# One decoder step on one core: window-value matmuls ahead of the key transposes, state-space input matmuls on zero-padded 128-row operands, and give-backs of the experts' results in pairs

## The chip, the cores and the metric

The kernel runs on one core of a Trainium2 chip. Its time is the device time of one execution in microseconds (us); the times shown are of three runs. The engines are TensorE (PE: matmuls and transposes), VectorE (DVE), ScalarE (ACT), GpSimd (POOL) and SyncE (SP, which here issues DMAs). They run side by side and are ordered by semaphores only.

## The reference, cut to what matters

One layer of a hybrid decoder runs for a prompt of 256 tokens and for 8 sequences of 8 new tokens with 2048 past positions. All arithmetic is in float32.

```
h = rms_norm(x); q, kv, gates, u_ssm, u_g, v_g = split(h @ w_in)
A = gated sum of compressed, top-16 selected and sliding-window attention   (16 heads, 4 KV heads)
B = s5_mixer(u_ssm)      # 32 groups of 16 channels, 64 complex states a group:
      x_re = einsum('btgc,gnc->btgn', ug, bb_re);  x_im = einsum('btgc,gnc->btgn', ug, bb_im)
      h = scan(h * a + x);  y = Re(C h) + D u;  y = gelu(y);  y = y * sigmoid(y @ glu_w + glu_b)
C = gmlp_mixer(u_g, v_g)
x = x + concat(rms_norm(A), rms_norm(B), rms_norm(C)) @ w_out
x = x + moe(rms_norm(x))   # top-1 of 4 groups, top-2 of its 4 experts:
      hid = silu(x @ w1[e]) * (x @ w3[e]);  y += (hid * gate[e]) @ w2[e]
```

## The kernel before

The program is a row of phases, each a block in which every engine has its own program; a new block starts when all engines are through the last. Products that need float32 precision on the fast path split both operands into a high and a low part and make three matmuls (`matmul_split`, lines 157 to 161); the attention and state-space phases use plain float32 matmuls, which the trace records as two matmul records each.

**Sample attention** (`phase_sample_attention`, line 1065) runs over the 8 sequences b; `step` (line 1179) is one iteration for TensorE and the loop has seven of them, with the last outside (`more` is False). TensorE computes the selected logits of b, transposes the window probabilities ("w0", "w1": tile `win_logits`), transposes the window and selected keys of b+1 ("wk0" to "k7"; `win_k_rows`, `sel_k_rows`), makes the first logits of b+1 (`first_logits`), multiplies window probabilities with window values (lines 1203 to 1208), transposes the selected probabilities "p0" to "p4" (`sel_logits`) and multiplies them with the values (loop at line 1214, one matmul for each of 16 pages; line 1220). In that loop, at page 12, the compressed probabilities of b+1 are transposed ("c", `cmp_logits`). Transposes go to two PSUM banks in turn; who copies each out stands in lists (lines 1014 to 1017): ScalarE takes w0, w1, the keys, p1 and p3; VectorE takes p0, p2, p4 and c. ScalarE's order in `step` is: w0, w1, ten key copies, the exponential of the selected logits (line 1419, semaphore `exp_s`), the two exponentials of the first logits of b+1, p1, p3. VectorE copies p0, p2 and p4 before it scales the compressed probabilities (line 1303, semaphore `pc_ready`) and copies "c". The keys of b+1 and the values of b are loaded by SyncE and GpSimd, half of the pages each; values wait for `pages_used`, keys for counts of transposes.

**State space** (`phase_s5`, line 1463). The state of one group pair fills 128 partitions, 16 such tiles. VectorE derives the coefficients by a chain of short operations (lines 1643 to 1680), TensorE transposes the input matrix (`bx`) and VectorE copies the result to `BT` (line 1699) and that of the output matrix to `CT` (line 1701). Then 32 input matmuls (line 1536) make the input of every state tile, real and imaginary: each contracts the 32 partitions of its group pair only, so four in a row lie in different rows of the array. They use four PSUM banks in turn; even ones are copied out by VectorE (line 1737, after the powers of lines 1704 to 1733), odd ones by ScalarE (line 1581). The recurrence follows on VectorE for the prompt and on GpSimd for the samples, then the corrections `fix` (line 1613), the last quarter of them on GpSimd with its own scratch tile `fp`.

**Experts** (`phase_moe`, line 2241). Tokens are packed in work items of up to 128 tokens of one expert group; this input makes four items. An item has 48 chunks of weights (1 MB each, ring of four): SyncE loads, ScalarE makes the high part, VectorE the low part, TensorE makes 12 matmuls of 512 columns. The order of matrices is w1(0), w3(0), w1(1), w2(0), w3(1), w1(2), w2(1) and so on, four chunks each. In chunk n ScalarE and VectorE split chunk n+3; ScalarE may start once TensorE is through chunk n-1 (`free`), and VectorE takes the split before any other work of chunk n. The result of item w-1 is given back to the tokens during item w: 12 units (`give_back`, line 2335, two matmuls into bank u mod 2 of `B`), each followed by VectorE's addition (`add_back`, line 2475); unit u waits for the addition of unit u-2. `BACK_AT` (line 2237) says before which chunk a unit stands. At chunk `PLACES_AT` TensorE transposes the placement matrix D, VectorE copies it and makes the next D (lines 2465, 2468), and a chunk later TensorE makes the next token ids (line 2325) and VectorE converts them. At chunks `turn_at` (the first is 10) the hidden rows are transposed into `B` (line 2390).

## Time and profile before

| | |
|---|---|
| runs (us) | 1984.99, 1974.87, 1972.33; median 1974.87 |
| the profiled execution | time 1984.99 us, span 1983.3 us |
| TensorE busy | 1626.7 us, 82% of the span |
| VectorE busy | 1198.1 us, 60% |
| ScalarE busy | 809.8 us, 41% |
| GpSimd busy | 271.6 us, 14% |
| mean granted TensorE clock | 0.884 of full speed |
| sample attention | about 680 to 927 us |
| state space | about 932 to 1105 us |
| experts | about 1329 us to the end |

The span runs from the first to the last instruction of one profiled execution; the time beside it is what that execution took on the device. Busy times leave out waits, register work and the issuing of DMAs. The granted clock is 1.0 at 2.4 GHz and 0.5 at 1.2 GHz. Times in the rows are microseconds from the start of the span unless ns is written. A line number such as L154 can be that of a helper.

### The profile page before, as it was taken

Reading aid. Unit: us, or ns where it says so; the run is one execution under the profiler, and the core shown is the slowest. Engines: PE = TensorE matmul, PEld = TensorE weight load, DVE = VectorE, ACT = ScalarE, POOL = GpSimd, SP = SyncE. Lnnn points to the kernel's source line nnn. Section 1 sums busy time; section 2 is a strip of 40 time slices with the busy share of each in tenths; the row PEclk is TensorE's granted clock in tenths of the full one; section 3 lists DMA queues with packets and bytes.
Section 4 is the critical chain, followed back from the end, with each engine's and each line's share of the span. In section 5 each row is a group of like instructions: output and inputs, shape, how many; then the busy total and the mean of one; then the engine's idle time right before and its main releaser. Section 6 shows DMA issues by size and latency. Waiting matters only on the chain. (4 is left out here: it accounts for less than half of the span.)

```text
span 1983.3 us, 25904 instructions
## 1 busy us (share of the span) xinstructions
PE 1626.7 (82%) x8192; PEld 1282.2 (65%) x8192; DVE 1198.1 (60%) x1680; ACT 809.8 (41%) x997; POOL 271.6 (14%) x351
## 2 busy tenths in 40 slices
PE   4899999999789889985303489668999999999998
PEld 3899996555577656663101267556787787787785
DVE  4233333664334455565897643466788788888888
ACT  4222222444335333341100432215666567576575
POOL 1000004442200245541332000010000000000000
PEclk9899999999757799997555589858999999999999
DMA  5844469998243477762000274126898898898896
GB/s 162 216 133 145 147 138 165 174 152 130 60 124 115 100 164 187 183 156 60 0 0 3 93 215 160 42 100 234 320 369 311 316 371 318 314 374 308 311 375 254
DMA packets 325410, 371.74 MB, mean 187 GB/s; under 512 B 193845, under 2 KB 227922, under 8 KB 314850
## 3 DMA queue, kind: packets, MB, share of 16 engines
q1 hardware_dynamic: 309650, 327.71, 54.3%
q0 software_dynamic: 14544, 43.01, 9.4%
q8 instruction: 29, 0.48, 0.1%
q10 hardware_dynamic: 1152, 0.26, 0.1%
q14 instruction: 35, 0.29, 0.1%
HBM read 362.84 MB, written 19.47 MB: 193 GB/s over the span
## 5 line engine op out<-in xcount | busy, mean ns | idle before, releaser
L154 DVE TENSOR_TENSOR w_low<-w_raw,w_high 128x2048 fp32r<-128x2048 f32 x212 | 485.0, 2291 | 144.0 <-ACT w_high L150 143.1
L150 ACT CAST w_high<-w_raw 128x2048 fp32r<-128x2048 f32 x212 | 404.3, 1911 | 233.4 <-PE ex_A L161 94.9
L159 PE MATMUL ex_A<-w_high,ex_XT_high 128*128 128x512 f32 x512 | 205.2, 401 | 0.0
L160 PE MATMUL ex_A<-w_low,ex_XT_high 128*128 128x512 f32 x512 | 203.7, 398 | 0.0
L161 PE MATMUL ex_A<-w_high,ex_XT 128*128 128x512 f32 x512 | 203.7, 398 | 0.0
L159 PE MATMUL proj_acc<-w_in_high,hT_high 128*128 128x296 f32 x448 | 135.5, 302 | 14.0 <-DVE w_in_low L154 14.0
L446 POOL DMA_DIRECT2D cmp_pages<-in_cache_kv_cmp x128 | 87.4, 687 | 384.6 <-issue 384.6
L160 PE MATMUL proj_acc<-w_in_low,hT_high 128*128 128x296 f32 x448 | 135.5, 302 | 0.0
L161 PE MATMUL proj_acc<-w_in_high,hT_low 128*128 128x296 f32 x448 | 135.0, 301 | 0.0
L569 PE MATMUL cmp_zps<-cmp_xT,cmp_w1s 128*128 128x512 f32 (+1 forms) x288 | 119.2, 569 | 10.3 <-DVE cmp_xT L623 6.7
L154 DVE TENSOR_TENSOR w_in_low<-w_in_slot,w_in_high 128x1184 fp32r<-128x1184 f32 x56 | 76.5, 1390 | 80.8 <-ACT w_in_high L150 80.8
L161 PEld LDWEIGHTS ex_A<-w_high,ex_XT 128*128 128x128 f32 x512 | 97.1, 190 | 23.4
L159 PEld LDWEIGHTS ex_A<-w_high,ex_XT_high 128*128 128x128 f32 x512 | 97.1, 190 | 23.0
L160 PEld LDWEIGHTS ex_A<-w_low,ex_XT_high 128*128 128x128 f32 x512 | 97.2, 190 | 22.7
L159 PE MATMUL ex_Y<-w_high,ex_hT_high 128*128 128x512 f32 x256 | 104.3, 407 | 0.0
L161 PE MATMUL ex_Y<-w_high,ex_hT 128*128 128x512 f32 x256 | 101.7, 397 | 0.0
L160 PE MATMUL ex_Y<-w_low,ex_hT_high 128*128 128x512 f32 x256 | 101.6, 397 | 0.0
L150 ACT CAST w_in_high<-w_in_slot 128x1184 fp32r<-128x1184 f32 x56 | 64.8, 1182 | 86.5 <-PE proj_acc L341 58.8
L569 PEld LDWEIGHTS cmp_zps<-cmp_xT,cmp_w1s 128*128 128x128 f32 x288 | 52.8, 198 | 68.8 <-issue 53.8
L159 PEld LDWEIGHTS proj_acc<-w_in_high,hT_high 128*128 128x128 f32 x448 | 85.5, 191 | 14.5 <-DVE w_in_low L154 14.5
L1547 PE MATMUL s_yps<-s_H,s_CT 128*32 128x320 f32 x64 | 9.3, 740 | 103.3 <-DVEq L1769 103.3
L161 PEld LDWEIGHTS proj_acc<-w_in_high,hT_low 128*128 128x128 f32 x448 | 85.8, 192 | 0.0
(518 smaller groups left out, 3061.7 us busy)
## 6 DMA issues: line engine op xcount, KB each, us to landing
w_raw<-in_expert_w SPq DMA_DIRECT2D x196, 1024.0 KB, 5.4
w_in_slot<-in_w_in SPq DMA_DIRECT2D x56, 592.0 KB, 4.9
cmp_pages<-in_cache_kv_cmp POOLq DMA_DIRECT2D x128, 128.0 KB, 7.9
cmp_pages<-in_cache_kv_cmp SPq DMA_DIRECT2D x128, 128.0 KB, 6.7
w_raw<-in_w_out SPq DMA_DIRECT2D x16, 1024.0 KB, 6.3
sel_k_rows<-in_cache_kv_sel POOLq DMA_DIRECT2D x64, 128.0 KB, 3.5
sel_k_rows<-in_cache_kv_sel SPq DMA_DIRECT2D x64, 128.0 KB, 3.5
sel_v_rows<-in_cache_kv_sel SPq DMA_DIRECT2D x64, 128.0 KB, 3.6
```

Of the source, the lines that this page charges most:

```text
L150: return copy(high.bitcast(F32R), x)
L154: return dve.tensor_tensor(low.bitcast(F32R), x, high, ALU.subtract)
L159: pe.matmul(out, r(a_high), r(b_high), start=start, stop=False)
L160: pe.matmul(out, r(a_high), r(b_low), start=False, stop=False)
L161: return pe.matmul(out, r(a_low), r(b_high), start=False, stop=stop)
L446: eng.dma_start(view(m.cmp_pages[u][(j % 2) * 64:(j % 2) * 64 + 64, j // 2, r2 * HD:], (P, 8), (1, HD)), page[r2]).then_inc(m.cmp_pages_in ...
L569: mm = pe.matmul(view(zps[:, kv, :], (q.hb, NKV), (16, q.tiles), (1, 16)), m.w1[:, kv, rp, :], mov, start=(rp == 0), stop=(rp == 7))
L1547: mm = pe.matmul(yps[r0:r0 + 32, i // 4, :T], CT[:, ri, i // 4, r0:r0 + 32], H[:, ri, i, :], start=(ri == 0), stop=(ri == 1))
```

## The change

In sample attention TensorE's program is reordered: the window-value matmuls come before the key transposes and first logits of the next sequence, and "c" is transposed ahead of the value loop, which then waits for all of "p0" to "p4" before its first matmul. The programs of the other engines stay. In the state-space phase `BT` gets a block of its own for each of the 16 tiles, cleared by GpSimd, of which only the 32 rows of the group pair are filled, by four copies instead of one; the 32 input matmuls contract all 128 partitions. GpSimd's scratch tile is dropped and `BT` serves in its place. In the experts' phase the 12 give-back units stand in pairs ahead of chunks 2 to 7, and the placement work moves from chunks 14 and 15 to 8 and 9; the waits of the hidden transposes are adapted.

```diff
--- before.py
+++ after.py
@@ -1195,28 +1195,27 @@
                 pe.wait_ge(exp_w, b + 1)
                 turn(g, "w0", [(Lw[:, t * P:t * P + P], P) for t in range(3)])
                 turn(g, "w1", [(Lw[:, 3 * P:4 * P], P), (Lw[:, 4 * P:4 * P + NTS], NTS)])
-                if more:
-                    turn_keys(b + 1, g)
-                    pe.wait_ge(sel_read, b + 1)
-                    first_logits(b + 1, g)
-
                 arrived(b, wv_in, 2)
                 g.wait_stored(pe, stored, "w1")
                 pe.wait_ge(o_done, b + 1)
                 for t in range(4):
                     pe.matmul(O[:, KVW:], pTw[:, t * P:(t + 1) * P], wvrows[:, t, :], start=(t == 0), stop=False)
                 pe.matmul(O[:, KVW:], pTw[:NTS, 4 * P:], new_v(2), start=False, stop=True).then_inc(wrows_used, 1)
+                if more:
+                    turn_keys(b + 1, g)
+                    pe.wait_ge(sel_read, b + 1)
+                    first_logits(b + 1, g)
 
                 pe.wait_ge(exp_s, b + 1)
                 for n, (lo, hi) in enumerate(((0, 4), (4, 8), (8, 12), (12, 15), (15, 17))):
                     turn(g, f"p{n}", [(Ls[:, t * P:t * P + w], w) for t, w in ((t, P if t < NPG else NTS) for t in range(lo, hi))])
+                if more:
+                    pe.wait_ge(pc_ready, b + 2)
+                    turn(g, "c", [(Lc[:], NC_S)])
                 arrived(b, v_in, NPG // 2)
+                g.wait_stored(pe, stored, "p4")
+                g.wait_stored(pe, stored, "p3")
                 for t in range(NPG):
-                    if t % 4 == 0 or t == 15:
-                        g.wait_stored(pe, stored, f"p{(t + 1) // 4}")
-                    if more and t == 12:
-                        pe.wait_ge(pc_ready, b + 2)
-                        turn(g, "c", [(Lc[:], NC_S)])
                     mm = pe.matmul(O[:, :KVW], pT[:, t * P:(t + 1) * P], vrows[:, t, :], start=(t == 0), stop=False)
                 mm.then_inc(pages_used, 1)
                 pe.matmul(O[:, :KVW], pT[:NTS, NPG * P:], new_v(1), start=False, stop=True).then_inc(o_ready, 1)
@@ -1471,14 +1470,14 @@
         bb, bx = sb("s5_bb", [P, 3, ST, SC]), sb("s5_bx", [P, 2, ST, 2, SC])
         cx = sb("s5_cx", [P, 2, 4, 2, SN])
 
-        BT, CT = sb("s5_BT", [P, 2, 4, P]), sb("s5_CT", [P, 2, 4, P])
+        BT, CT = sb("s5_BT", [P, 2, ST, P]), sb("s5_CT", [P, 2, 4, P])
         uT, H = sb("s5_uT", [P, 4, T]), sb("s5_H", [P, 2, ST, T])
         h0 = sb("s5_h0", [P, 2, NB, ST])
         a2, ai2 = sb("s5_a_re", [P, 2, ST]), sb("s5_a_im_signed", [P, 2, ST])
         t1, t2 = sb("s5_t1", [P, 2, ST, CH]), sb("s5_t2", [P, 2, ST, CH])
         q1, q2 = sb("s5_q1", [P, 2, ST, NB]), sb("s5_q2", [P, 2, ST, NB])
         pw, carry = sb("s5_powers", [P, 2, ST, CH]), sb("s5_carry", [P, 2, ST, CH])
-        fx, fp = sb("s5_fix", [P, 2, 4, (CH - 1) * CH]), sb("s5_fix_pool", [P, 2, 4, (CH - 1) * CH])
+        fx = sb("s5_fix", [P, 2, 4, (CH - 1) * CH])
         jump, jump_i = sb("s5_jump_re", [P, 4, 2, ST]), sb("s5_jump_im_signed", [P, 4, 2, ST])
         endp, ends, endrow = sb("s5_end_p", [P, 2, ST]), sb("s5_end_s", [P, 2, NB, ST]), sb("s5_end_rows", [P, 3, P])
         y, yg, sg = sb("s5_y", [P, 4, T]), sb("s5_yg", [P, 4, T]), sb("s5_sig", [P, 4, T])
@@ -1489,7 +1488,7 @@
         bx_ready, turned, stored, x_made, x_stored = n_("bx_ready"), n_("turned"), n_("stored"), n_("x_made"), (n_("x_stored_v"), n_("x_stored_a"))
         init, pool_step, fixed, fixed_last, s_done = n_("sample_ready"), n_("pool_step"), n_("fixed"), n_("fixed_last"), n_("sample_done")
         y_made, y_ready, gelu, z_made, sig, sq_ready = n_("y_made"), n_("y_ready"), n_("gelu"), n_("z_made"), n_("sig"), n_("sq_ready")
-        n_ready, n_high, carried = n_("norm_ready"), n_("norm_high"), n_("carried")
+        n_ready, n_high, carried, zeroed = n_("norm_ready"), n_("norm_high"), n_("carried"), n_("zeroed")
         sum_made, rms, ends_ready, ends_turned, ends_stored = n_("sum_made"), n_("rms"), n_("ends_ready"), n_("ends_turned"), n_("ends_stored")
         block = ctx.enter_context(nc.Block())
         AR, AI = m.feat[:, FEAT_AT["ssm_a_re"][0]:][:, :ST], m.feat[:, FEAT_AT["ssm_a_im"][0]:][:, :ST]
@@ -1532,8 +1531,7 @@
                 ri, i = divmod(j, ST)
                 if j >= 4:
                     pe.wait_ge(x_stored[j % 2], j // 2 - 1)
-                r = slice(i % 4 * 32, i % 4 * 32 + 32)
-                pe.matmul(tps[:, j % 4, :T], BT[r, ri, i // 4, :], uT[r, i // 4, :], start=True, stop=True).then_inc(x_made, 1)
+                pe.matmul(tps[:, j % 4, :T], BT[:, ri, i, :], uT[:, i // 4, :], start=True, stop=True).then_inc(x_made, 1)
 
             pe.wait_ge(s_done, 1)
             for i in range(ST):
@@ -1626,13 +1624,14 @@
         @block.gpsimd
         def _(pool):
             c = Chain(pool, pool_step)
+            pool.memset(BT[:], 0.0).then_inc(zeroed, 1)
             pool.wait_ge(init, 1)
             for j in range(1, NS):
                 recur(pool, c, at_s(j), at_s(j - 1), NB, q1[:], q2[:], a2[:, 0, :], ai2[:, 0, :])
             c.link(pool.tensor_copy(ends[:], view(H[:, 0, 0, 2 * P + (NS - 1) * NB:], (ST * T, 2), (1, NB), (T, ST))))
             pool.sem_inc(s_done, 1)
             pool.wait_ge(carried, 1)
-            fix(pool, c, fp, 3)
+            fix(pool, c, BT, 3)
             pool.sem_inc(fixed_last, 1)
 
         @block.vector
@@ -1696,7 +1695,11 @@
                 elif n == 3:
                     c = dve.tensor_copy(view(h0[:, 0, 0, :], (1, 2 * P)), tps[:, 3, :2 * P])
                 elif n < 6:
-                    c = dve.tensor_copy(view(BT[:, n % 2, 0, :], (1, 512)), tps[:, n % 4, :])
+                    if n == 4:
+                        dve.wait_ge(zeroed, 1)
+                    for r in range(4):
+                        rows = slice(r * 32, r * 32 + 32)
+                        c = dve.tensor_copy(view(BT[rows, n % 2, r, :], (4 * P, 4), (1, P)), view(tps[rows, n % 4, :], (P, 4), (1, P)))
                 else:
                     c = dve.tensor_copy(view(CT[:, n % 2, 0, :], (1, 512)), tps[:, n % 4, :])
                 c.then_inc(stored, 1)
@@ -2234,8 +2237,8 @@
             v.link(ts(slot, slot, -1.0, None, ALU.add))
 
 
-BACK_AT = {n: u for u, n in enumerate((1, 2, 3, 4, 5, 6, 7, 8, 9, 11, 12, 13))}
-PLACES_AT = 14
+BACK_AT = {n: (2 * n - 4, 2 * n - 3) for n in range(2, 8)}
+PLACES_AT = 8
 
 
 def phase_moe(nc, m, io):
@@ -2360,13 +2363,10 @@
                         pe.wait_ge(silu if mat == "w1" else gated, w * NE + e)
                     for c in range(4):
                         n = 4 * q + c
-                        if n in BACK_AT:
-                            u = BACK_AT[n]
+                        for u in BACK_AT.get(n, ()):
                             if u == 0:
                                 pe.wait_ge(y_low, w * 4 + 4)
                                 pe.wait_ge(g_ready, w + 1)
-                            if u == 10:
-                                pe.wait_ge(h_low, w * NE + 1)
                             if u >= 2:
                                 pe.wait_ge(added, w * 12 + (u - 1))
                             give_back(u, B[:, u % 2, :]).then_inc(back, 1)
@@ -2382,8 +2382,6 @@
                             f_ = turn_at.index(n)
                             pe.wait_ge(gated, w * NE + (f_ + 1))
                             if f_ == 0:
-                                pe.wait_ge(added, w * 12 + 9)
-                            if f_ == 1:
                                 pe.wait_ge(DT_ready, w + 1)
                                 pe.wait_ge(id_ready, w + 2)
                             for f in range(4):
@@ -2493,8 +2491,7 @@
                     if n + AHEAD >= RING:
                         split(w, n + AHEAD)
                     mat, e = order[n // 4]
-                    if n in BACK_AT:
-                        u = BACK_AT[n]
+                    for u in BACK_AT.get(n, ()):
                         dve.wait_ge(back, w * 12 + (u + 1))
                         add_back(u, B[:, u % 2, :], added)
                     if n == PLACES_AT:
```

## Rows read from the trace of the kernel before

**Rows 1.** Busy us by stretch: length, PE, PEld, DVE, ACT, POOL; clock, DMA share, GB/s.
```profile
708.00:924.00 216.00, 192.16 (x1064) 131.18 (x1062) 120.25 (x390) 76.18 (x149) 97.20 (x130) 0.98 0.67 159
932.00:1105.00 173.00, 45.84 (x201) 25.19 (x201) 139.46 (x264) 16.84 (x32) 50.72 (x44) 0.54 0.00 1
1351.00:1984.00 633.00, 599.72 (x2607) 476.28 (x2606) 518.60 (x344) 408.86 (x264) 4.63 (x8) 0.98 0.89 322
```

**Rows 2.** Timeline, TensorE, one attention step: start, us, operation, out, in, count, [idle before].
```profile
790.94 1.09 PE L1140 MATMUL sa_tps<-cpack,win_k_rows 128*128 128x128 f32 x8 [0.35 <-ACT win_pT L1266]
...
798.92 1.99 PE L1207 MATMUL sa_O<-win_v_rows,win_pT 128*128 128x256 f32 x8
...
801.48 1.09 PE L1140 MATMUL sa_tps<-cpack,sel_logits 128*128 128x128 f32 x8
...
804.63 5.35 PE L1220 MATMUL sa_O<-sel_v_rows,sel_pT 128*128 128x256 f32 x24
```

**Rows 3.** Timelines, ScalarE and VectorE, same step: end of line 1419's exponential; line 1303.
```profile
799.89 0.19 ACT L1419 ACTIVATION_READ_ACCUMULATOR sel_logits<-sel_logits,sa_neg_max 128x1 f32 x1
...
805.48 0.28 DVE L1303 TENSOR_SCALAR cmp_logits<-cmp_logits,sa_rden 128x127 f32<-128x127 f32 x1
```

**Rows 4.** Timeline, TensorE, keys of step 0, and window values of the last step.
```profile
706.74 6.42 PE L1140 MATMUL sa_tps<-cpack,sel_k_rows 128*128 128x128 f32 x32 [5.73 <-DMA sel_k_rows<-in_cache_kv_sel]
...
903.95 1.97 PE L1207 MATMUL sa_O<-win_v_rows,win_pT 128*128 128x256 f32 x8 [0.87 <-ACT win_pT L1266]
```

**Rows 5.** Timeline, VectorE: four operations on 32 partitions each; first copy of BT.
```profile
813.10 1.22 DVE L1372 SCALAR_TENSOR_TENSOR sa_out<-sa_O,sa_fac,sa_cmp_out 32x64 f32<-32x64 f32 x4
...
943.37 0.69 DVE L1699 COPY s_BT<-s_tps 128x512 f32<-128x512 f32 x1
```

**Rows 6.** Timeline, TensorE: the first three groups of input matmuls, of eight.
```profile
946.67 0.82 PE L1536 MATMUL s_tps<-s_uT,s_BT 32*128 32x320 f32 x8 [0.78 <-DVE s_CT L1701]
954.87 1.84 PE L1536 MATMUL s_tps<-s_uT,s_BT 32*128 32x320 f32 x8 [7.38 <-DVE s_H L1737]
956.89 1.83 PE L1536 MATMUL s_tps<-s_uT,s_BT 32*128 32x320 f32 x8 [0.18 <-DVE s_H L1737]
```

**Rows 7.** Line 1562, the GLU matmuls: ns min/median/max, first and last start.
```profile
L1562 PE MATMUL s_yps<-s_yg,s_glu_w x32: 432/433/873, 1082.6 to 1092.8; 128*128 128x320 f32 x32
```

**Rows 8.** Line 978's memset (ns), and timelines of GpSimd and VectorE at 1331 us.
```profile
L978 POOL MEMSET pa_q_padded<- x1: 3512/3512/3512, 534.3 to 534.3; 128x4096 f32 x1
...
1331.08 1.82 POOL L2282 MEMSET ex_y<- 128x2048 f32 x1
...
1331.20 2.04 DVE L2468 TENSOR_SCALAR ex_D<-cpack,ex_slot 128x128 f32<-128x128 f32 x3
```

**Rows 9.** Waits of TensorE, experts: us in total, times, longest.
```profile
PE ex_B L2338 <- DVE ex_gate L2491: 8.2, 3, 2.8
PE ex_B L2376 <- DVE proj L2478: 6.9, 4, 1.7
PE ex_B L2390 <- DVE proj L2478: 6.9, 4, 1.7
```

**Rows 10.** Timelines, TensorE, then VectorE, experts, item 1, chunks 8 to 14.
```profile
1533.19 0.39 PE L2338 MATMUL ex_B<-ex_y_high,ex_DT 128*128 128x512 f32 x1
...
1536.44 0.40 PE L2338 MATMUL ex_B<-ex_y_high,ex_DT 128*64 128x512 f32 x1
...
1541.59 0.66 PE L2390 MATMUL ex_B<-cpack,ex_hid 128*128 128x128 f32 x4 [1.72 <-DVE proj L2478]
...
1538.65 2.29 DVE L154 TENSOR_TENSOR w_low<-w_raw,w_high 128x2048 fp32r<-128x2048 f32 x1 [0.21 <-ACT w_high L150]
1540.86 0.68 DVE L2478 TENSOR_TENSOR proj<-ex_B,proj 64x512 f32<-64x512 f32 x1
...
1556.81 2.29 DVE L154 TENSOR_TENSOR w_low<-w_raw,w_high 128x2048 fp32r<-128x2048 f32 x1 [0.29 <-ACT w_high L150]
...
1559.61 0.68 DVE L2468 TENSOR_SCALAR ex_D<-cpack,ex_slot 128x128 f32<-128x128 f32 x3
```

## The prediction, made before the change was run

> **What bounds the kernel now.** I read the page of the profile first (shares by engine, the 40 slices, the costliest groups), then busy times by stretch for the three phases that the change touches, then for each of them who waited for whom, and last the timelines engine by engine. The page shows TensorE busy for 82% of the span, so the question for each phase is whether TensorE is what ends it. The busy times by stretch [rows 1] answer it: in sample attention TensorE is busy 192 of 216 us, in the experts' phase 600 of 633 us, both at a granted clock near full speed (2.4 GHz). Whatever makes TensorE stand still there, or makes it do more, is paid in full. The state-space phase is the reverse: VectorE is busy 139 of 173 us, TensorE 46, mostly at half clock (1.2 GHz), and the phase is a chain of VectorE steps with one stretch in which TensorE feeds it. No DMA enters these sums: expert weights move at 322 GB/s in the third stretch, and TensorE stands there for VectorE, not for weights [rows 9].
>
> **Part A, sample attention.** Two things move in TensorE's order; the copy engines keep theirs.
>
> (1) The window-value matmuls (lines 1203 to 1208) go ahead of the key transposes. They now stand right behind the transposes of their own probabilities and must wait until ScalarE has copied "w1". The last step of the loop already has this order, since it turns no keys: TensorE waits 0.87 us there [rows 4], against 0.35 us before the first key transpose in the other steps [rows 2]. The matmuls take 801.48 - 798.92 = 2.56 us [rows 2]. So the keys start 0.87 - 0.35 + 2.56 = 3.1 us later, and with them ScalarE's ten key copies and, queued behind them on ScalarE, the exponential of the selected logits, which ended at 800.08 [rows 3]; it will end near 803.2. Until now these 2.56 us of matmuls covered just that exponential. TensorE finds nothing in their place: it ends the first logits at 798.92 + 3.1 = 802.0, waits for 803.2, and starts the transposes "p0" there instead of at 801.48, +1.7 us.
>
> (2) The transpose "c" leaves the value loop (it stood at tile 12, long after its data were ready) and stands ahead of it, with the waits for "p3" and "p4". The data of "c" are ready when VectorE has scaled them, behind its copy of "p4": 805.48 + 0.28 = 805.76 [rows 3], now +1.7 = 807.5. With 0.1 for the transpose the value matmuls start at 807.6 instead of 804.63 [rows 2], +3.0, and lose the 0.1 of "c" inside the loop. A step becomes 2.9 us longer.
>
> This holds for six steps. In step 0 TensorE stood 5.73 us waiting for the DMA of the first keys [rows 4]; the 2.56 us of window matmuls fall into that wait, so this step pays only the wait for "c", less what starting earlier gives: I take 0.5. The last step has order (1) already and gets the waits for "p3" and "p4" alone, 0.7. **A = 6 x 2.9 + 0.5 + 0.7 = 18.6 us.** Bounds: if the scaling of "c" were early, (1) alone costs 1.7 x 6 = 10; if two more waits per step bring the clock down for a stretch in some steps, up to 25. The transfers of later steps have no less time than before, since the period grows.
>
> **Part B, state space.** Three costs in one chain, then none.
>
> (1) GpSimd now clears BT (128x4096) as the phase opens. The same memset took 3.51 us [rows 8]. At the start of the experts' phase three short tensor_scalar of VectorE took 2.04 us together, ending just after GpSimd's memset that ended at 1332.90 [rows 8]: they stood still behind it. In the state-space phase VectorE's first tensor_scalar (line 1646) comes a few tenths after the phase opens, on the chain, so I charge 3.0 us; the lower bound is 0, if these small operations slip through. (The Trainium skill, SBUF — State Buffer, section Who interferes with whom, calls the shared port pair an exclusive lock that a tensor_scalar in a 2-port mode contends for and that is held for a whole instruction. By that rule the charge is the same, and rows 8 agree.)
>
> (2) Two copies of BT become eight of a quarter of the partitions each. One has 512 elements per partition, as before, so it takes the same 0.69 us [rows 5]: rows by partitions do not divide the time. Copies that start at different partitions follow with a gap: four of 32 partitions take 1.22 us, 0.31 apart for 0.28 each [rows 5]. Eight at 0.72 are 5.8 us. Now it is from 943.37 to the first matmul at 946.67 [rows 5, 6] for four copies; it becomes 5.8 + 1.4 (the two CT copies) = 7.2, +3.9. VectorE's powers and state copies are queued behind, and everything shifts with them.
>
> (3) The 32 input matmuls lose their row tiles. Now four with 32 rows each share the array: the first four (8 records) are through in 0.82 us at full clock [rows 6]. At half clock a group of four comes every 956.89 - 954.87 = 2.02 us, eight groups in all. With all 128 rows they run one behind another. Price of one: 256 columns take 2 x 5.35/24 = 0.446 us at full clock [rows 2], 320 columns 0.557, at half clock 1.1. The first four run while VectorE is still at its powers and cost nothing, as today (TensorE stands 7.38 us after them [rows 6]). The other 28 take 14.1 us today. At full clock they take 15.6, at half 31. Which? The GLU matmuls of this phase, 128x320 and back to back, start at half clock and go over to full: records of 873 ns at first, 432 in the median [rows 7]. I take four at half and 24 at full: 17.2 us, +3.1. (The Trainium skill, TensorE: Matmul & The Clock Gate, section Part 3: Packing small matmuls, reports 3.07 times the rate from four row tiles. That speaks against this edit; by that factor four serial matmuls of 2.2 us would replace 0.73, which rows 6 allow, and the sum stays, since today's groups are paced by copies and clock.)
>
> **B = 3.0 + 3.9 + 3.1 = 10.0 us.** Bounds: without the block and with full clock at once 5; at half clock throughout 24. Using BT as the scratch of GpSimd's fix changes no operation: 0.
>
> **Part C, experts.** Twelve units of "give back" (two matmuls, then an addition by VectorE) were spread one to a chunk over chunks 1 to 13; now they come in pairs in chunks 2 to 7, and D's transposes, token ids follow at 8 and 9. Prices: a chunk with a unit takes 1536.44 - 1533.19 = 3.25 us for 14 equal matmuls [rows 10], so a unit is 0.46 and a chunk alone 2.79. The order on VectorE decides. In chunk n it first splits the weights of chunk n+3, which ScalarE can start only when chunk n-1 is done, and only then adds. From the start of chunk 9 (1536.44) that split starts at 1538.65, the addition lies at 1540.86 to 1541.54, and TensorE goes on at 1541.59 [rows 10]: the first bank comes back 5.15 us after the chunk's start, the second 0.6 later. One unit per chunk has two chunks' time for that (6.5 us). A pair has one, and it is 0.93 + 2.79 = 3.72 us long. So TensorE will wait about 1.5 us in a chunk; the long chunk then lets VectorE catch up, and the next pair waits little. I lay the six chunks out one after the other with these prices, VectorE's leftover work at the item's start (chunk 2 finds it busy) and ScalarE's silu: waits of 2.3 at chunk 3, 2.1 at 5, 1.6 at 7. Then at chunk 8 D's transposes wait 0.4 for the last two additions, and at chunk 9 the ids wait for the new D, which is ready 2.2 + (1560.29 - 1556.81) = 5.7 us after chunk 8 starts [rows 10], while TensorE gets there after 3.8: 1.9. Together 8.3 us.
>
> Removed: the wait before the first unit, 2.8 us in three items [rows 9] (it moves behind chunk 1, which takes 2.79, and is gone); the waits at chunks 10 and 14, 1.7 each in every item [rows 9], 1.9 from matmul to matmul. At chunk 10 TensorE also waits for the token ids now, but these are ready before it arrives. Items 1 to 3: 8.3 - 2.8 - 3.8 = +1.7; item 0, without the first wait, 7.7 - 3.8 = +3.9. **C = 3 x 1.7 + 3.9 = 9.0 us.** Bounds: 0, if VectorE keeps pace better than laid out; 18, if the longer waits bring the clock down for a stretch in most items.
>
> **Sum.** 18.6 + 10.0 + 9.0 = 37.6 us. The profiled execution has a span of 1983.3 us and took 1984.99; it would become 2022.6. It is the slowest of the three runs shown, 10.1 above their median, so against the median of 1974.87 the forecast is 2012.5 us.
>
> **Rivals.** *R1, not slower.* VectorE's additions come back in time, so pairs cost TensorE no wait. Then chunks 2 to 9 lose 8.3 us of waits: C = 9.0 - 3 x 8.3 - 7.7 = -23.6, the total 18.6 + 10.0 - 23.6 = +5, about 1980. It decides when the second bank is back within 3.7 us of a chunk's start; 5.8 by rows 10 speaks against it. *R2, the clock.* The input matmuls stay at half clock (B = 24), as they do today although TensorE is 90% busy there [rows 6], and new waits bring the clock down in attention and the experts: +25 + 24 + 10 = +59, 2034 us. The GLU rows speak against the first half. *R3, hidden reordering.* In attention the exponential or the keys are not what TensorE waits for, A = 1 and the total +20, 1995 us. The 0.17 to 0.35 us gaps of TensorE in every step (as in rows 2) leave little room for that.
>
> **Numbers.** Forecast (all three parts pay) 0.75, R2 0.10, R3 0.07, R1 0.05, something not named 0.03. The range takes in R3 and R2's middle: 1994 to 2032. About 1% is what a measurement of this kernel can tell from no change. Slower by over 1% (above 1994.6): forecast, R2, over half of R3: 0.90. Within 1%: R1 and the rest of R3, 0.07. Faster 0.03.
>
> **What would show it.** A: a wait of TensorE near 1.2 us for the exponential of line 1419 and one near 1.2 us before "c" in each step; key transposes 3.1 us later after the window transposes. B: VectorE's line 1646 or 1647 taking about 3 us; eight copies at line 1699; input matmuls one by one, 0.56 us apart after a few at 1.1; the phase 10 us longer. C: waits at line 2338 for line 2478 in chunks 3, 5, 7, at 2325 for 2468, none at chunk 1. Wrong would be: no wait at 1419 (A falls to little), or give-back pairs without waits (R1).

## The result and the profile after

The changed kernel takes 2026.3 us, the median of four runs (2021.97 to 2037.4), against 1973.6 us for the kernel before beside it (1971.81 to 1984.99). The ratio is 1.026, with an interval of 1.021 to 1.031: slower, by about 53 us, where the forecast had 37.6. The forecast was 2012.5 us, the range 1994 to 2032. The profiled execution took 2022.37 us, its span is 2020.7 us; the prediction had set 2022.6 us against that of before.

The busy times of the same three phases after the change (length, PE, PEld, DVE, ACT, POOL; clock, DMA share, GB/s):
```profile
698.00:940.00 242.00, 197.31 (x1045) 132.66 (x1043) 121.69 (x392) 74.40 (x147) 96.71 (x130) 0.96 0.65 142
947.00:1130.00 183.00, 51.45 (x201) 31.51 (x201) 148.78 (x275) 17.74 (x34) 54.21 (x45) 0.60 0.01 1
1373.00:2021.00 648.00, 611.27 (x2607) 480.67 (x2606) 518.48 (x344) 407.83 (x264) 4.62 (x8) 0.97 0.87 315
```
Against [rows 1] all three stretches are longer (216 to 242, 173 to 183, 633 to 648 us) though TensorE has the same matmuls in attention and in the experts' phase (the first stretch holds 19 records fewer than before, only by where it is cut). Its busy time grows there all the same, by 5.2 and 11.6 us, and the granted clock fell, 0.98 to 0.96 and 0.98 to 0.97: part of the added time is TensorE standing still, part is TensorE working more slowly. In the second it has other matmuls.

To compare kernels I cut each profiled execution at the same instructions: attention runs from the first transposes of window logits to the first transpose of the state-space phase, that phase to its first GLU matmul, the experts' phase from VectorE's first operation in it to the end.

| us | before | after | difference | predicted |
|---|---|---|---|---|
| start of attention | 698.8 | 689.0 | -9.8 | 0 |
| attention | 233.4 | 258.6 | +25.2 | +18.6 |
| state space | 150.5 | 160.4 | +10.0 | +10.0 |
| between | 246.4 | 243.2 | -3.2 | 0 |
| experts | 654.3 | 669.5 | +15.1 | +9.0 |

The three changed phases give +50.3 us, near the 52.7 between the medians. The two rows of phases that nobody edited differ because the one profiled execution of before was long there. In the prompt attention (530 to 680 us) its granted clock was lower:
```profile
530.00:680.00 150.00, 126.98 (x590) 110.43 (x591) 56.97 (x122) 59.01 (x228) 11.35 (x11) 0.64 0.38 113
```
The same query of the kernel after:
```profile
530.00:680.00 150.00, 124.34 (x639) 106.44 (x636) 63.91 (x140) 62.31 (x235) 19.39 (x22) 0.71 0.45 128
```
Nothing there was edited. Of the eleven experiments below ten start attention at 688 to 695 us, and one, `b_memset`, whose only edit lies after attention, at 699.8, again with a granted clock of 0.64 in that stretch. So this differs from one execution to the next, and the span to which I had added my sum was 9.8 us long by it, and 3.2 in the stretch between. The forecast of 2022.6 us for that execution met a measured 2022.37 by two errors that cancelled: the changed phases cost 12.7 us more than I said, the rest 13.0 less. That it came so close was luck.

The experts' phase scatters too. In the eight kernels that leave it as it was (before and seven of the experiments) it takes 653.2 to 658.5 us in the profiles, 656.1 on average, so the 654.3 of before is near the low end, and a difference against it of up to 4 us shows nothing by itself. Attention without an edit takes 232.6 to 235.6 us, the state-space phase 149.7 to 150.5.

**Attention.** One undisturbed step, TensorE (start, us, operation, out, in, count, idle before and what ended it):
```profile
852.24 0.77 PE L1140 MATMUL sa_tps<-cpack,win_logits 128*128 128x128 f32 x5
853.68 1.99 PE L1202 MATMUL sa_O<-win_v_rows,win_pT 128*128 128x256 f32 x8 [0.67 <-ACT win_pT L1265]
856.23 1.09 PE L1140 MATMUL sa_tps<-cpack,win_k_rows 128*128 128x128 f32 x8
...
865.50 1.09 PE L1140 MATMUL sa_tps<-cpack,sel_logits 128*128 128x128 f32 x8 [1.45 <-ACT sel_logits L1418]
...
869.92 0.37 PE L1140 MATMUL sa_tps<-cpack,cmp_logits 128*127 128x128 f32 x1 [1.10 <-DVE cmp_logits L1302]
870.34 7.14 PE L1219 MATMUL sa_O<-sel_v_rows,sel_pT 128*128 128x256 f32 x32
...
883.62 0.55 PE L1140 MATMUL sa_tps<-cpack,win_logits 128*128 128x128 f32 x3
```
Both waits stand where the prediction put them: 1.45 us for the exponential before "p0", 1.10 us for the scaling before "c". From the window transposes to "p0" it is 13.26 us, to the value matmuls 18.10; before, 11.65 and 14.80. The step takes 31.38 us instead of 28.12.

**State space.** One of VectorE's first operations in the phase, before the change:
```profile
932.62 0.17 DVE L1646 TENSOR_SCALAR s_small<-s_small 128x16 f32<-128x16 f32 x1
```
After it: GpSimd and VectorE as the phase opens, then the copies of BT and CT, then the input matmuls:
```profile
947.57 3.51 POOL L1627 MEMSET s_BT<- 128x4096 f32 x1 [25.80 <-POOLq L2580]
...
947.93 0.17 DVE L1643 TENSOR_TENSOR s_small<-s_dt,feat 128x16 f32<-128x16 f32 x1
948.05 3.06 DVE L1645 TENSOR_SCALAR s_small<-s_small 128x16 f32<-128x16 f32 x1
951.15 0.17 DVE L1646 TENSOR_SCALAR s_small<-s_small 128x16 f32<-128x16 f32 x1
...
961.68 5.61 DVE L1702 COPY s_BT<-s_tps 32x512 f32<-32x512 f32 x8
967.32 1.29 DVE L1704 COPY s_CT<-s_tps 128x512 f32<-128x512 f32 x2
...
968.67 4.64 PE L1534 MATMUL s_tps<-s_uT,s_BT 128*128 128x320 f32 x8 [4.53 <-DVE s_CT L1704]
976.87 17.37 PE L1534 MATMUL s_tps<-s_uT,s_BT 128*128 128x320 f32 x56 [3.56 <-DVE s_H L1740]
```
The same operation on 16 elements a partition (L1646 before, L1645 after) takes 3.06 us instead of 0.17, to the end of the memset. Eight quarter copies take 5.61 us (5.8 predicted). The last 28 input matmuls run one behind another in 17.37 us (17.2 predicted), against seven groups at 2.02 us before [rows 6].

**Experts.** TensorE's waits in the phase (us in total, times, longest):
```profile
PE ex_B L2341 <- DVE proj L2476: 19.4, 12, 2.0
PE ex_B L2328 <- DVE ex_D L2466: 6.5, 4, 1.7
...
PE ex_B L2376 <- DVE proj L2476: 1.0, 4, 0.3
```
and in item 1, TensorE at chunks 3, 5, 7, 8 and 9:
```profile
1543.30 0.50 PE L2341 MATMUL ex_B<-ex_y_high,ex_DT 128*128 128x512 f32 x1 [1.96 <-DVE proj L2476]
...
1554.40 0.50 PE L2341 MATMUL ex_B<-ex_y_high,ex_DT 128*128 128x512 f32 x1 [1.70 <-DVE proj L2476]
...
1563.43 0.45 PE L2341 MATMUL ex_B<-ex_y_high,ex_DT 128*64 128x512 f32 x1 [1.19 <-DVE proj L2476]
...
1567.76 0.64 PE L2376 MATMUL ex_B<-cpack,ex_D 128*128 128x128 f32 x3 [0.24 <-DVE proj L2476]
...
1573.02 0.92 PE L2328 MATMUL ex_B<-cpack,ex_D 128*128 128x1 f32 x6 [1.63 <-DVE ex_D L2466]
```
The three groups of [rows 9] are gone, 22.0 us of waiting, and 26.9 us have come in their place, in the chunks that the prediction named.

### The profile page after: what moved, and what is told of

It is laid out like the page before. It is cut to its first block and busy times, and to the rows that moved or that the text cites. A ratio compares the mean times of both kernels' runs of the same rounds, so it can differ in the third digit from the quotient of the medians.

```text
span 2020.7 us, 25909 instructions
## 1 busy us (share of the span) xinstructions
PE 1639.8 (81%) x8192; PEld 1285.0 (64%) x8192; DVE 1205.8 (60%) x1686; ACT 808.1 (40%) x997; POOL 274.9 (14%) x352
## 5 line engine op out<-in xcount | busy, mean ns | idle before, releaser
L159 PE MATMUL ex_A<-w_high,ex_XT_high 128*128 128x512 f32 x512 | 209.9, 410 | 0.0
```

Source lines behind the costliest of these rows:

```text
L159: pe.matmul(out, r(a_high), r(b_high), start=start, stop=False)
```

## Experiments

**Each part alone.** Theory: the three parts add up and each is one of the predicted chains. Rival: one part carries the loss, or the parts hide one another. `a_only`, `b_only` and `c_only` are the kernel before with one part of the diff each: the sample attention loop; the state-space phase; the experts' phase with BACK_AT and PLACES_AT.

> The kernel before with the change's order in sample attention alone. Theory: the attention phase pays 25 us (18.6 of waits as predicted, the rest because in some steps the new waits bring TensorE's clock down), so about 1973.6 + 25 = 1999 us, and the phase, from the first window transposes to the first transpose of the state-space phase, lasts 258 us instead of 233. Rival 1: only the waits of the prediction belong to this order, and what went beyond them in the changed kernel came from how its phases fell together: 252 us and 1992. Rival 2: reordering TensorE alone costs nothing: 1974.

Measured: 2005.14 us (four runs) against 1977.53 (ten), ratio 1.014 (1.010 to 1.017). Attention is 258.9 us in its profile, +25.5. The state-space phase is as before (150.4 us); the experts' phase, not edited, takes 657.2 us, within its scatter.

> The kernel before with the change's state-space phase alone. Theory: +10 us, 1984 us: the chain of VectorE begins 3 us later behind GpSimd's memset, eight copies take 3.9 more, the serial input matmuls 3.1 to 3.4. Rival: the matmuls stay at half clock when nothing else is changed, +24, 1998 us. Rival on the other side: the copies and the memset hide behind TensorE, under +4.

Measured: 1995.43 us, 1984.57 to 2003.8 in four runs, ratio 1.010 (1.007 to 1.014). The state-space phase is 160.9 us in the profile, +10.5.

> The kernel before with the change's experts' phase alone. Theory: +15 us, 1989 us, with waits of TensorE at chunks 3, 5, 7 and 9 of every item and two stretches at half clock in every item. Rival: the waits alone, +9, 1983 us, the stretches at half clock having come from the state of the clock that the earlier phases left. Together the three kernels should add up to the change's 52.7 us within the scatter of the runs; a sum far from it would say that the parts interact.

Measured: 1988.09 us (seven runs), ratio 1.006 (1.004 to 1.008). The experts' phase is 668.4 us, +14.1. Its waits of TensorE are those of the whole change:
```profile
PE ex_B L2338 <- DVE proj L2473: 19.1, 12, 2.0
PE ex_B L2325 <- DVE ex_D L2463: 6.5, 4, 1.6
```
By their profiles the parts add up to 25.5 + 10.5 + 14.1 = 50.1 us, the whole change to 50.3: within the scatter of some us, no part hides another. By their medians they give 27.6 + 17.9 + 10.6 = 56 against 52.7. B is the one whose timed difference (17.9) is far from its phase.

**Why did b_only take longer than its phase?** The same kernel once more, unchanged, with a second profile.

> The change's state-space phase alone once more, for a second profile of it: the four executions timed lay between 1984.6 and 2003.8 us, wider than those of the kernel before. If the scatter is in this phase, the stretch from the first input matmul to the recurrence, 28.3 and 28.9 us in two profiles, shows another value, up to 43 us with all matmuls at half clock. If it lies in other phases, the stretch is 28 to 29 us again and the state-space phase 160 to 161 us.

Measured: 1983.89 us, with the phase at 160.5 us and attention and experts as before. In the two profiles of this kernel the phase agrees within 0.4 us. Executions that took up to 2003.8 us were timed without a profile, so where they lost their time isn't located.

The next four kernels, and this one, were executed once each, so they are read by their phases and not by their times.

**The two moves of part A apart.** Theory: the window matmuls cost 1.7 us a step, "c" another 1.2 to 1.3. Rival for the stretched steps: only the second wait brings the clock down.

`a1_window_first` has the window-value matmuls first, and "c" and the waits for the stored tiles where they were:
```diff
+                arrived(b, wv_in, 2)
+                g.wait_stored(pe, stored, "w1")
+                ... the window-value matmuls ...
                 if more:
                     turn_keys(b + 1, g)
-                arrived(b, wv_in, 2)
-                ... the window-value matmuls ...
```

> Of the order in attention only the first half: window-value matmuls ahead of the key transposes; the transpose of the compressed probabilities stays inside the value loop. Theory: TensorE's wait of 1.45 us for the exponential stays, the one of 1.1 us ahead of 'c' goes; a step takes 28.1 + 1.6 = 29.7 us instead of 31.4, and none or few steps are stretched by half clock, since the second wait is what fills the stretch with idle time. Rival: the steps with half clock (33.1 us in the changed kernel) come from the wait for the exponential and stay: about half of the steps at 31.4.

Measured: 1991.44 us beside 1976.97. Attention is 243.0 us, +9.6. Of the six steps behind the first, four take 29.72 us, +1.60, and two take 30.93 though only one of the two waits is there:
```profile
PE sa_tps L1140 <- ACT sel_logits L1418: 8.7, 6, 1.5
```

`a2_c_first` has only the other move:
```diff
+                if more:
+                    pe.wait_ge(pc_ready, b + 2)
+                    turn(g, "c", [(Lc[:], NC_S)])
                 arrived(b, v_in, NPG // 2)
+                g.wait_stored(pe, stored, "p4")
+                g.wait_stored(pe, stored, "p3")
                 for t in range(NPG):
-                    if t % 4 == 0 or t == 15: ...
-                    if more and t == 12: ...
```

> Only the second half: 'c' transposed ahead of the value loop, behind the waits for all selected probabilities; window-value matmuls where they were. Theory: a wait of 1.1 us before 'c' and 0.3 to 0.4 for a transpose that now stands alone, so a step takes 28.1 + 1.5 = 29.6 us, no wait for the exponential. Rival: the wait is shorter here because VectorE reaches the scaling earlier when TensorE is not late: under 28.7. With the first half, the two should add up to the 3.3 us of the changed kernel's undisturbed steps.

Measured: 1995.55 us. Attention is 251.6 us, +18.2. Two clean steps take 29.76 us, +1.64, one takes 30.22, and three of six 31.1 to 31.5. (Step 0 takes 37.07 against 34.65, but this edit isn't its cause: it took 36.85 in c_adds_first below, whose attention is that of before. It waits for the first keys' DMA.) The one wait of this edit:
```profile
PE sa_tps L1140 <- DVE cmp_logits L1303: 6.9, 6, 1.4
```
So 1.60 + 1.64 = 3.24 us, and the clean step with both has 3.26: the prices of the two moves add. But the rival fell, and with it my expectation: either wait alone is enough to bring steps of half clock. TensorE had been busy until each of these waits of 1.1 to 1.5 us. In the kernel after, two stretches of the value matmuls of a step that took 33.1 us show it: TensorE is busy throughout, at a granted clock (third from the end) of 0.65 and 0.78, so at 1.2 GHz for about 70% and 45% of the time:
```profile
806.00:809.00 3.00, 3.00 (x10) 2.45 (x11) 0.43 (x4) 0.00 (x0) 0.75 (x1) 0.65 0.79 204
...
809.00:812.00 3.00, 3.00 (x13) 2.52 (x12) 0.00 (x0) 0.00 (x0) 0.00 (x0) 0.78 0.08 17
```

**The terms of part B apart.** Theory: the block costs 3.0 us, the copies 3.9, the serial matmuls 3.1. Rivals: small operations slip past the memset; and for the matmuls, that row tiles were worth nothing or very much.

`b_row_tiles` is b_only with the row tiles given back:
```diff
-                pe.matmul(tps[:, j % 4, :T], BT[:, ri, i, :], uT[:, i // 4, :], ...
+                r = slice(i % 4 * 32, i % 4 * 32 + 32)
+                pe.matmul(tps[:, j % 4, :T], BT[r, ri, i, :], uT[r, i // 4, :], ...
```

> The state-space part of the change with GpSimd's memset and the eight copies, but the input matmuls again on 32 rows each (the padded tile is filled and cleared, its zero rows are not read). Theory: the stretch from the first matmul to the recurrence goes back from 28.3 to 24.9 us, the stretch before it stays at 21.1 instead of 14.5; the phase costs +6.6. Rival: part of the serial matmuls' cost is hidden and part of the 6.6 comes from them: then both stretches change.

Measured: 1983.55 us. The stretch before the first input matmul stays at 21.1 us (14.5 in before), the stretch from there to the start of the recurrence goes back to 24.93 us (24.92 in before, 28.3, 28.9 and 29.3 in the kernel after, b_only and b_only_again, with 128 rows). So of part B 6.6 us are the stop behind the memset and the copies and 3.4 to 4.4 the serial matmuls. With row tiles the groups look as before:
```profile
951.59 1.83 PE L1536 MATMUL s_tps<-s_uT,s_BT 32*128 32x320 f32 x8 [6.76 <-DVE s_H L1742]
953.60 1.84 PE L1536 MATMUL s_tps<-s_uT,s_BT 32*128 32x320 f32 x8 [0.18 <-DVE s_H L1742]
```

`b_memset` is the kernel before with only the memset, on GpSimd's own scratch:
```diff
-        fx, fp = sb(...), sb("s5_fix_pool", [P, 2, 4, (CH - 1) * CH])
+        fx, fp = sb(...), sb("s5_fix_pool", [P, 2, ST, P])
         ...
             c = Chain(pool, pool_step)
+            pool.memset(fp[:], 0.0).then_inc(zeroed, 1)
             ...
+            pool.wait_ge(zeroed, 1)
             fix(pool, c, fp, 3)
```

> The kernel before with nothing of the change but GpSimd's memset of 128x4096 at the start of the state-space phase (of its scratch tile, made that large). Theory: VectorE's first tensor_scalar waits behind it and the chain starts 3 us later: first transposes to first input matmul 17.5 us instead of 14.5. Rival: the memset is free, 14.5, and the eight copies alone make the 6.6.

Measured: 1988.5 us beside 1976.97, with the first input matmul 2.9 us later after the phase's first transposes (17.38 against 14.49). Most of the other 8.6 us isn't the memset's: attention, which lies ahead of it, began at 699.8 us here, 5 to 11 later than in the other experiments. VectorE and GpSimd:
```profile
932.83 3.51 POOL L1629 MEMSET s_fix_pool<- 128x4096 f32 x1 [24.80 <-POOLq L2585]
...
933.19 0.17 DVE L1646 TENSOR_TENSOR s_small<-s_dt,feat 128x16 f32<-128x16 f32 x1
933.30 3.07 DVE L1648 TENSOR_SCALAR s_small<-s_small 128x16 f32<-128x16 f32 x1
```
The memset alone makes VectorE stand still. The tensor_tensor that began during the memset was not held up (0.17 us), the tensor_scalar behind it was. The Trainium skill, SBUF — State Buffer, section Who interferes with whom, makes this distinction: a VectorE operation in a 2-port mode, which a tensor_scalar can enter, contends with GpSimd, and a tensor_tensor with two inputs in SBUF only with a GpSimd instruction that reads SBUF. Both rows agree (3.07 us and 0.17), if the memset reads nothing and the tensor_scalar ran in such a mode, which the trace doesn't name.

**Part C: is it the pairs or the place of the additions?** Theory: TensorE waits because the additions stand behind the split of weights on VectorE. Rival: a pair is simply more than VectorE can add in a chunk. `c_adds_first` is c_only with the two swapped on VectorE:
```diff
-                    if n + AHEAD >= RING:
-                        split(w, n + AHEAD)
                     for u in BACK_AT.get(n, ()):
                         dve.wait_ge(back, w * 12 + (u + 1))
                         add_back(u, B[:, u % 2, :], added)
+                    if n + AHEAD >= RING:
+                        split(w, n + AHEAD)
```

> The change's experts' phase alone (give-backs in pairs at chunks 2 to 7), but VectorE adds a pair before it takes the weight split of its chunk. This tests rival R1 of the prediction by making its condition true. Theory (pairs cost waits only because each addition is queued behind a split that starts 2.2 us into the chunk): both banks are back about 2 us after the chunk starts, TensorE's waits at chunks 3, 5, 7 and 8 vanish (6.4 us an item), only the 1.7 to 1.9 us for the new D at chunk 9 stays, and with the waits at least half of the eight stretches at half clock; the experts' phase takes 668 - 26 - 5 = 637 us, the kernel about 1957. Rival: VectorE is simply too full (3.5 of the 3.7 us of a pair chunk), the waits move to the weights' low parts, and the phase stays near 668 us.

Measured: 1966.08 us (ten runs) against 1976.89, ratio 0.993 (0.991 to 0.995). The experts' phase is 640.6 us, 27.8 less than with the same pairs in c_only, 13.7 less than before. The waits at the units are gone; only that for the new D at chunk 9 is left:
```profile
PE ex_B L2325 <- DVE ex_D L2463: 8.4, 4, 2.1
```
VectorE in c_only, a pair's chunk (the split is idle 4.07 us for ScalarE, and the two additions stand behind it):
```profile
1518.06 2.29 DVE L154 TENSOR_TENSOR w_low<-w_raw,w_high 128x2048 fp32r<-128x2048 f32 x1 [4.07 <-ACT w_high L150]
1520.26 1.28 DVE L2473 TENSOR_TENSOR proj<-ex_B,proj 128x512 f32<-128x512 f32 x2
```
and in c_adds_first, where no operation of these waits:
```profile
1507.82 1.28 DVE L2473 TENSOR_TENSOR proj<-ex_B,proj 128x512 f32<-128x512 f32 x2
1509.02 2.28 DVE L154 TENSOR_TENSOR w_low<-w_raw,w_high 128x2048 fp32r<-128x2048 f32 x1
1511.22 1.28 DVE L2473 TENSOR_TENSOR proj<-ex_B,proj 128x512 f32<-128x512 f32 x2
```
VectorE has time for a pair in a chunk. What cost TensorE its time was that a short addition that TensorE needs was queued behind an operation that itself waits for ScalarE.

**Later instead of earlier.** If the waits come from asking too soon, the units should be spread and moved back. `late_give_back` keeps one unit to a chunk and VectorE's order of before:
```diff
-BACK_AT = {n: u for u, n in enumerate((1, 2, 3, 4, 5, 6, 7, 8, 9, 11, 12, 13))}
-PLACES_AT = 14
+BACK_AT = {n: u for u, n in enumerate((2, 3, 4, 5, 6, 7, 8, 9, 11, 12, 13, 14))}
+PLACES_AT = 15
```
The semaphore counts of the turns, of the low part of the hidden rows and of the places follow it, and the token ids are turned two chunks behind PLACES_AT.

> The kernel before with its give-backs still one to a chunk but each a chunk later: units at chunks 2 to 9 and 11 to 14, placement at 15, token ids at 17; the hidden transposes at chunk 10 wait for the addition of unit 6 instead of unit 8. Theory (what counts is that a bank has two chunks to come back, and that nothing asks for it sooner): the wait before the first unit (2.8 us, three items), at chunk 10 and at chunk 14 (1.9 from matmul to matmul, four items each) are gone, 8.4 + 15.2 = 23.6 us, and one or two stretches at half clock with them: about 1948 us. Rival: the weights' DMA takes over as the bound, since it moves 322 GB/s on average already: little is gained, 1965 to 1974 us.

Measured: 1953.47 us (four runs), ratio 0.988 (0.985 to 0.992). The experts' phase is 631.5 us, 22.8 less than before. One wait in each item is left, for the low part of the hidden rows:
```profile
PE ex_B L2338 <- DVE ex_hT L154: 6.7, 4, 1.7
```
The rival, that the transfer of the weights takes over as the bound, wasn't borne out. ScalarE's waits for the weights:
```profile
ACT w_high L150 <- DMA w_raw<-in_expert_w: 37.9, 44, 1.5
```
Before, these were 35.0 us in 38 waits, so they hardly grew, and TensorE shows none for the weights.

`later_give_back` moves units 8 to 11 to chunks 12 to 15, and the places to 16, behind that low part.

> The kernel before with one give-back unit a chunk at chunks 2 to 9 and 12 to 15, placement at 16 and token ids at 18. In the version with units from chunk 11 TensorE still waited 1.7 us in each item for the low part of the hidden rows before unit 8, which reuses their bank; a chunk later it is there anyway. Theory: 4 x 1.7 less than that version, experts' phase 625 us instead of 631.5 and 654, kernel about 1947 us. Rival: the weights' DMA, for which ScalarE waits in half of the later chunks by now, takes the gain back: 1953 us.

Measured: 1945.31 us (six runs, 1940.8 to 1947.5), ratio 0.983 (0.980 to 0.986): faster than both kernels. The phase is 623.4 us, 31 less than before. Of TensorE's waits behind the phase's opening, which is the same in both kernels, these are left. The first two lie at its end, where the last item is given back, the third at its start, and before had all three:
```profile
PE ex_A L2338 <- DVE proj L2478: 2.2, 1, 2.2
PE ex_A L2338 <- DVE ex_y L154: 2.1, 1, 2.1
PE ex_B L2352 <- DVE ex_XT L154: 1.4, 1, 1.4
```
Of the 31 us, 22.0 are the waits of [rows 9]. TensorE also had fewer stretches at half clock in the phase, three where before had six, which at the 1.2 to 1.7 us that one costs in the attention steps gives 4 to 5 more (an estimate). The rest, 4 to 5 us, I haven't placed.

## Why the prediction was right, and where it was not

**Sign and cause were right.** Slower by over 1%, all three parts pay, each by the chain described. The size was short, 37.6 us against about 50 in the three phases, most of it by the half clock that A and C had in their bounds and not in their sums.

**A: right mechanism, 18.6 us predicted, 25.2 measured.** Step 0 changed by -0.4 us (+0.5 predicted), less than it varies without an edit (33.7 to 36.9), and the last one by +1.0 (+0.7). The six others gave +24.6 instead of 17.4. Two terms of "a step becomes 2.9 us longer" were mis-sized. The +1.7 for "p0" measured 1.61, but the transpose "c" ahead of the value matmuls holds them up by 0.42 us (869.92 to 870.34), not 0.1, since it now stands alone behind a wait: a clean step costs 3.26. And three of the six were stretched to 33.1 us by half clock, 1.7 us more each, 5.1 together. That stood in the bounds ("two more waits per step bring the clock down for a stretch in some steps, up to 25") and not in the sum. So the six steps cost 7.2 us more than laid out (2.2 by the price of a clean step, 5.1 by the clock), step 0 and the last 0.6 less.

**B: every term close.** The stop behind the memset and the copies cost 6.6 us (6.9 predicted), the stop alone 2.9 (3.0); the serial matmuls 3.4 (3.1 predicted; 4.0 and 4.4 in the two profiles of b_only); together 10.0. The input matmuls did go over to full clock, as the GLU rows [rows 7] had suggested: granted 0.50 to 980 us, 0.88 in the next 4 us and 1.00 from 984 on.

**C: right places, 9.0 us predicted, 15.1 measured.** In item 1 the waits were 1.96, 1.70, 1.19, 0.24 and 1.63 us; add 0.17 for each from matmul to matmul and they are a little below the 2.3, 2.1, 1.6, 0.4 and 1.9 laid out. What the sum lacked was the clock again. TensorE fell to half clock about twice in every item, 11 stretches in the phase (behind its opening) against 6 in the profile of before and 6 to 9 in the other kernels whose experts' phase isn't edited. Item 1 shows it behind the wait at chunk 3, on a busy TensorE:
```profile
1545.00:1549.00 4.00, 4.00 (x13) 3.10 (x13) 2.24 (x3) 0.00 (x0) 0.00 (x0) 0.67 0.99 297
```
Added up over windows of 1 us, TensorE's granted clock comes to 36.6 us at 1.2 GHz behind the phase's opening, against 20.5 before. Those 16 us more, at half speed, cost at most 8. The new waits less the old are 26.9 - 22.0 = 4.9 us. Together that is 13 of the 15 us by which the stretch grew, so about half of part C's cost is clock and a third is waiting, where the sum had waiting alone. TensorE's busy time grew by 11.6 us there, 3 to 4 more than the clock accounts for, and that isn't placed. The bound had the clock too ("if the longer waits bring the clock down for a stretch in most items"). Against the average of the unedited phases, 656.1 us, part C costs 12 to 13 us, nearer to the 9.0 than the single profile of before makes it.

**The rivals.** R1 (pairs cost no wait) isn't what this change does, and its condition was the right one: c_adds_first brings the banks back in time, and the phase falls by 13.7 us below before. Its price, -23.6, was too large: it let the wait for the new D at chunk 9 go as well (1.9 us in each of four items), which the timing of the pairs doesn't touch, and 8.4 us of it remained. R2's first half (input matmuls at half clock) fell, its second half was partly true: the clock gave some 5 us in attention and some 8 in the experts. R3 fell with the waits at the exponential.

**The reference point.** Adding the sum to the median, not to the slow profiled execution, was right: that one's extra 10 us lay in the prompt attention and didn't come again in the execution that was profiled after the change. So the forecast for the median was low by what A and C were short of, 6.6 + 6.1 = 12.7 us, most of 2026.3 - 2012.5 = 13.8.

**Open.** Why a wait of 1.1 to 2.0 us brings the clock down is not shown, only that such stretches come with the waits. What made some executions of b_only take 10 to 20 us longer than its profiled ones; and which of the waits in an item or a step brings the half clock in one execution and not in the next (a_only and the kernel after have it in different steps).

## What to carry to other kernels

Where two engines hand banks to and fro, look at what the short operation that frees a bank is queued behind: putting the additions ahead of a long operation that itself waits turned a loss of 14 us into a gain of 14, and keeping them one to a chunk and asking for them one or two chunks later gained 31. A wait put into a dense run of matmuls costs more than its length; here waits of 1.1 to 1.5 us brought a further 1.2 to 1.7 us of half clock in a third to a half of the attention steps that had them, and a forecast should carry that as a term of its sum. Before adding a sum to a profiled execution, find the phase in which that execution differs from the median.

## What was not expected of the hardware

- Waits of 1.1 to 1.5 us, ahead of which TensorE was busy, were followed by half clock in two and in three of the six middle steps with one such wait (a1_window_first, a2_c_first) and in three of six with two (after); no middle step of the nine kernels without these waits had it. Such a step was longer by 1.2 us in a1_window_first and by 1.7 in after. In the experts' phase the kernel with waits of up to 2.0 us at five chunks had 11 stretches at half clock, later_give_back, with none there, had 3. The Trainium skill, TensorE: Matmul & The Clock Gate, section A second HAM failure mode: psum-queue depth-cycling, reports for another kernel, which cycles through PSUM banks, that frequent short idle times between groups of matmuls make the clock go back and forth between its levels. The counts here point the same way, though these waits are single ones.
- Row tiles lose their advantage where the copies pace them. Four tiles at a time came every 2.02 us, with TensorE 91% busy and a granted clock of 0.50 throughout; the same 28 matmuls with all 128 rows, each filling the array alone, took 17.37 us against 14.1, at a granted clock that rose from 0.50 to 1.00.
- A 3.51 us memset on GpSimd held up a tensor_scalar on 16 elements a partition of VectorE for 3.07 us and let a tensor_tensor that started beside it through in 0.17.
